# Where a head's row of forget-gate sums is loaded: into the score buffer itself, from a second DMA queue

**Profile.** How to read it: one execution, slowest core, us unless ns; L and a number is a source line. 1 busy time by engine, 2 the same in 40 slices (tenths; PEclk the granted TensorE clock), 3 DMA queues, 4 the chain that set the end, 5 groups by cost and what they waited for, 6 DMA issues and landing times.

```text
span 352.2 us, 5411 instructions; the slowest of 8 cores (346.1 to 352.2 us)
## 1 busy us (share of the span) xinstructions
PE 334.4 (95%) x2040; PEld 293.4 (83%) x2040; DVE 245.6 (70%) x449; ACT 212.1 (60%) x395; POOL 0.2 (0%) x4
## 2 busy tenths in 40 slices
PE   8799999999999789999999999999999996997995
PEld 7788999998988578888988988999898885875665
DVE  2718465766698789846654784566649887898895
ACT  3768766646565578436550672456347756678892
POOL 0000000000000000000000000000000000000000
PEclk9899999999999999999999999999999999899999
DMA  7999715425473876133431564225263728899941
GB/s 184 309 335 317 231 56 137 141 76 149 121 204 113 211 219 190 52 90 119 146 124 30 194 195 118 63 61 183 88 206 83 243 106 254 222 282 306 343 151 60
DMA packets 29001, 59.13 MB, mean 168 GB/s; under 512 B 3328, under 2 KB 3968, under 8 KB 28976
## 3 DMA queue, kind: packets, MB, share of 16 engines
q1 hardware_dynamic: 28976, 58.79, 54.5%
HBM read 58.19 MB, written 0.59 MB: 167 GB/s over the span
## 4 chain that ended last, share of the span: by engine, by line
PE 84%; DMA 8%; DVE 3%; ACT 2%; issue 1%; SPq 1%
PE pj L631 20%; PE pj L644 17%; PE pj L641 17%; DMA w_raw<-w 6%; PE pv L850 4%; PE tp L653 3%; PE pj L638 3%; PE pj L635 3%; PE pj L751 3%; PE sc L825 2%; DMA x_raw<-xq 2%; PE sc L826 2%; PE sc L631 2%; DVE w_l L1098 2%; PE sc L644 1%
## 5 line engine op out<-in xcount | busy, mean ns | idle before, releaser
L1098 DVE TENSOR_TENSOR w_l<-w_raw,w_h 128x512 fp32r<-128x512 f32 (+1 forms) x152 | 99.3, 686 | 31.6 <-ACT w_h L857 30.9
L857 ACT ACTIVATE w_h<-w_raw 128x512 fp32r<-128x512 f32 (+1 forms) x152 | 89.9, 626 | 32.5 <-DMA w_raw<-w 31.5
L631 PE MATMUL pj<-w_h,x_hl 128*128 128x256 f32 (+2 forms) x248 | 78.3, 316 | 3.2 <-ACT x_hl L930 2.1
L644 PE MATMUL pj<-w_l,x_hl 128*128 128x256 f32 (+2 forms) x228 | 70.2, 308 | 0.0
L641 PE MATMUL pj<-w_h,x_hl 128*128 128x256 f32 (+2 forms) x228 | 70.0, 307 | 0.0
L631 PEld LDWEIGHTS pj<-w_h,x_hl 128*128 128x128 f32 x248 | 47.7, 192 | 5.7 <-ACT x_hl L930 2.4
L631 PE MATMUL pj<-x_hl,w_h 128*128 128x512 f32 x120 | 47.8, 398 | 0.0
L644 PEld LDWEIGHTS pj<-w_l,x_hl 128*128 128x128 f32 x228 | 43.4, 190 | 2.7 <-DVE w_l L1098 0.6
L641 PEld LDWEIGHTS pj<-w_h,x_hl 128*128 128x128 f32 x228 | 43.6, 191 | 1.8 <-issue 0.2
L644 PE MATMUL pj<-x_hl,w_h 128*128 128x512 f32 x92 | 35.9, 390 | 0.0
L641 PE MATMUL pj<-x_hl,w_l 128*128 128x512 f32 x92 | 35.9, 390 | 0.0
(11 more groups left out here) (206 smaller groups left out, 593.4 us busy)
## 6 DMA issues: line engine op xcount, KB each, us to landing
w_raw<-w SPq DMA_DIRECT2D x148, 256.0 KB, 3.8
cb<-c_scratch SPq DMA_DIRECT2D x16, 512.0 KB, 4.9
tok<-x_tok SPq DMA_DIRECT2D x8, 512.0 KB, 12.3
x_raw<-xq SPq DMA_DIRECT2D x8, 256.0 KB, 8.1
x_raw<-xq SPq DMA_DIRECT2D x4, 512.0 KB, 14.9
w_raw<-w SPq DMA_DIRECT2D x3, 272.0 KB, 7.9
gpost_b<-g_post SPq DMA_DIRECT2D x1, 512.0 KB, 9.5
x_own<-x_tok SPq DMA_DIRECT2D x1, 512.0 KB, 10.9
```

Source lines behind the costliest of these rows:

```text
L631: pe.matmul(dst, a_h, b_h, start=start, stop=False)
L644: return pe.matmul(dst, a_h, b_l, start=False, stop=stop)
L857: return act.activation(dst, src, ACT.Copy, scale=scale)
L1098: dve.tensor_tensor(slot_at(w_l, m), slot_at(w_raw, m), f32(slot_at(w_h, m)), ALU.subtract).then_inc(w_lo, 1)
```

**Old kernel.**

| what | before |
|---|---|
| two timed runs | 352.85 us and 367.52 us, median 360.19 us |
| profiled execution, its own time | 353.85 us |
| its span on the slowest core | 352.2 us (the cores: 346.1 to 352.2) |
| TensorE busy | 334.4 us, 95% of the span |
| VectorE busy | 245.6 us, 70% |
| ScalarE busy | 212.1 us, 60% |
| GpSimd busy | 0.2 us, 4 instructions |
| DMA queue q1 | 28,976 packets, 58.79 MB, 54.5% of 16 engines |

**Computes.**

```python
hn = rms_norm(x, norm_pre)
q, k, v, z_attn, f_logit, u_pool, z_pool = split(hn @ w_in)
log_f = log_sigmoid(f_logit + b_f)
c = cumsum(log_f, axis=1)                       # one row of 1024 for each of 16 heads
for each head, each block of 128 queries:
    s = q @ k.T * head_dim ** -0.5 + c[queries, None] - c[None, keys]
    pr = softmax(where(causal, s, -inf))
    o = pr @ v
attn = o * silu(z_attn)
pool = multi_scale_pool(u_pool) * silu(z_pool)
h = x + rms_norm(concat(attn, pool) @ w_out, norm_post)
out = h + sigmoid(h @ w_pg) * (p @ w_pe)
```

**Patch.** There are now two buffers `e_sb`, used by turns, and no buffer `cb`: the row of head n is loaded into `e_sb[n % 2]`, and `shift n` reads it from there and writes the shifted scores over it. GpSimd, which issued no loads before, issues the sixteen rows. It waits for the stored sums once, and from head 2 on for the end of `turn n-2`, the last reader of that buffer. SyncE's waits for `shift n-1` and VectorE's waits for `turn n-1` go away. The places of `cload` in the list have no more effect than their order.

```diff
--- before.py
+++ after.py
@@ -349,8 +349,8 @@
         k_st = [sb("k_st0", [P, 2, S], F32R)]
         k1_region = place[0]
         k_st.append(sb("k_st1", [P, 2, S], F32R))
-        e_sb = sb("e_sb", [P, S])
-        cb = sb("cb", [P, S])
+
+        e_sb = [sb("e_sb0", [P, S]), sb("e_sb1", [P, S])]
         q_region = place[0]
         q_st = sb("q_st", [P, HEADS, 2, P], F32R)
         pt_region = place[0]
@@ -445,7 +445,7 @@
         x_in = [[sem(f"x_in{j}_{c}") for c in range(len(X_CHUNKS[j]))] for j in range(XPARTS)]
         w0_in = [sem(f"w0_in{n}") for n in range(V0_SLOTS)]
         w_in = [sem(f"w_in{j}") for j in range(RING + LATE_RING)]
-        cb_in = sem("cb_in")
+        cb_in = [sem("cb_in0"), sem("cb_in1")]
         gpost_in, xown_in = sem("gpost_in"), sem("xown_in")
         p_in = sem("p_in")
         c8_stored = sem("c8_stored")
@@ -587,13 +587,6 @@
 
                     sp.wait_ge(c8_ready, 1)
                     sp.dma_start(c8_dram, c8[:]).then_inc(c8_stored, 16)
-                elif e == ("cload", 0):
-                    sp.wait_ge(c8_stored, 16)
-                    sp.dma_start(cb[:], c8_dram[0:1, :].broadcast_to([P, S])).then_inc(cb_in, 16)
-                elif e[0] == "cload":
-                    n = e[1]
-                    sp.wait_ge(s_shifted, n)
-                    sp.dma_start(cb[:], c8_dram[n:n + 1, :].broadcast_to([P, S])).then_inc(cb_in, 16)
                 elif e == ("late", 0):
                     done(sp, LAST_X)
                     sp.dma_start(p_raw[:], p_own).then_inc(p_in, 16)
@@ -834,7 +827,7 @@
                     for q in range(2):
                         if n:
                             pe.wait_ge(t_lo, 2 * (n - 1) + q + 1)
-                        turn_blocks(tp[:, 4 * q:4 * q + 4], [e_sb[:, b * P:(b + 1) * P] for b in range(4 * q, 4 * q + 4)])\
+                        turn_blocks(tp[:, 4 * q:4 * q + 4], [e_sb[n % 2][:, b * P:(b + 1) * P] for b in range(4 * q, 4 * q + 4)])\
                             .then_inc(t_ready, 1)
                 elif e[0] == "values":
                     n = e[1]
@@ -974,7 +967,7 @@
                     n = e[1]
                     s = slice(n % 2, n % 2 + 1)
                     act.wait_ge(s_shifted, n + 1)
-                    act.activation(e_sb[:], e_sb[:], ACT.Exp, bias=neg_max[:, s], scale=-1.0, accum_out=den[:, n:n + 1])\
+                    act.activation(e_sb[n % 2][:], e_sb[n % 2][:], ACT.Exp, bias=neg_max[:, s], scale=-1.0, accum_out=den[:, n:n + 1])\
                        .then_inc(e_done, 1)
                 elif e[0] == "turned":
                     n = e[1]
@@ -1006,6 +999,17 @@
                     act.activation(mix_ssq[:, 2:3], mix_ssq[:, 2:3], ACT.Sqrt, bias=eps_sb[:], scale=1.0 / D)\
                        .then_inc(mix_rms, 1)
                     act.activation(warm[:, 1:2], eps_sb[:], ACT.Tanh)
+
+        @block.gpsimd
+        def _(pool):
+            for e in SCRIPT:
+                if e[0] == "cload":
+                    n = e[1]
+                    if n == 0:
+                        pool.wait_ge(c8_stored, 16)
+                    if n >= 2:
+                        pool.wait_ge(t_ready, 2 * (n - 1))
+                    pool.dma_start(e_sb[n % 2][:], c8_dram[n:n + 1, :].broadcast_to([P, S])).then_inc(cb_in[n % 2], 16)
 
         @block.vector
         def _(dve):
@@ -1189,11 +1193,8 @@
                     n = e[1]
                     s = slice(n % 2, n % 2 + 1)
                     dve.wait_ge(s_ready, n + 1)
-                    dve.wait_ge(cb_in, 16 * (n + 1))
-                    if n:
-                        dve.wait_ge(t_ready, 2 * n)
-
-                    dve.tensor_tensor_reduce(e_sb[:], sc[:], cb[:], -SCALE, 3e38, ALU.add, ALU.min, neg_max[:, s])\
+                    dve.wait_ge(cb_in[n % 2], 16 * (n // 2 + 1))
+                    dve.tensor_tensor_reduce(e_sb[n % 2][:], sc[:], e_sb[n % 2][:], -SCALE, 3e38, ALU.add, ALU.min, neg_max[:, s])\
                        .then_inc(s_shifted, 1)
                 elif e[0] == "zs":
                     g = e[1]
```

**Predicted.** The prediction took TensorE to bound the kernel where the change acts, busy for all 140.00 us from 150 to 290 us. From the profiled 353.85 us it summed -1.0 - 1.0 + 0.6 to 352.5 us, range 347 to 359 us.

**Effect.** The edit cost 0.89% of the run time.

| | before | changed |
|---|---|---|
| median of all timed runs | 353.09 us (12 runs, 351.42 to 368.42) | 357.7 us (13 runs, 354.27 to 371.49) |
| ratio to before | | 1.0089, 95% interval 1.0054 to 1.0125 |
| profiled execution, its own time | 353.85 us | 354.26 us |
| span of the slowest core | 352.2 us | 352.5 us |
| mean span of the 8 cores of the profiled execution | 349.2 us | 350.5 us |

The changed kernel is slower by 0.9%. The ratio is taken from the runs in which all cores kept nearly the same clock, and so it is smaller than the ratio of the two medians. The two profiled executions differ by 0.4 us only: that of before took longer than nine of its twelve timed runs, and that of after was as short as the shortest of its thirteen. So the slowest cores of the two profiles must not be set against each other.

The account below looks back on a forecast made before the run.

Parts of the forecast that it names:

- The row itself is not waited for: Before the sixteen shifts VectorE idled 4.2 us, all for the scores, so the second buffer takes nothing from the path.
- The tightest head, 11: Head 11's buffer is free at 241.7 us, its scores start at 249.99 us, and the row takes 4.9 us to land.
- SyncE's 18.5 us of waiting behind shifts: Three SyncE waits, at most 7.4 us each, go; a following weight load helps only where TensorE lacks weights.
- Row 3 leaves the stretch of 118 to 127 us: TensorE idles 2.1 us there; a 512 KB row goes some 10 us ahead, and half is counted, -1.0 us.
- Row 15 moves ahead of the stretch of 303 to 318 us: DMA engines are 0.96 busy there; the last row's 2.1 us of traffic moves ahead, half of it worth -1.0 us.
- The queue of its own costs 0.6 us: Sixteen transfers on their own queue share the engines with weight loads they used to follow in order: estimated +0.6 us.

**Why the prediction was wrong.**

It forecast 352.5 us, a gain of 0.4%, with 0.73 for no change over 2%. The kernel became slower by 0.89% (ratio 1.0054 to 1.0125). Its median of 357.7 us lies inside the range of 347 to 359 us, and the change is under 2%, but the direction was wrong.

**The main cause.** The rows left the places behind the weight loads where TensorE did not feel them. The changed kernel issues a row as soon as its buffer is free, and that put row 3 ahead of a group of 8 weight loads near 107 us, and row 15 ahead of 10 near 290 us. The loads behind them land later, ScalarE splits them later, and TensorE waits. With two buffers and all waits as in the changed kernel, but the rows issued by SyncE where it issued them before, the kernel was level with the kernel before (353.23 us against 352.54 us, ratio 0.9998, interval 0.9976 to 1.002). With all sixteen rows issued by SyncE at the places of the changed kernel (early), and nothing else changed, it was slower by 1.0% (0.58% to 1.42%). With rows 3 and 15 alone moved to their early places it was slower by 0.49% (interval 0.30% to 0.68%): the ten weight loads behind row 15 took 8.1 us to land in place of 6.2, and TensorE was idle for 1.96 us from 300 to 313 us in place of 0.42. The other fourteen rows were not tried one by one.

**The row itself is not waited for.** Right. In the changed kernel, too, VectorE waited before its shifts for the scores alone, 2.8 to 4.2 us on a core. The tightest head, 11, had its row in time. So the second buffer could bring nothing, and the run with the rows back where SyncE issued them shows that it cost nothing either.

**SyncE's 18.5 us of waiting behind shifts takes nothing from the path.** Right in the mechanism. The waits went, and two weight loads left 6.0 and 3.1 us earlier (issued near 213 us before), at a time at which TensorE was busy almost without a gap (idle for 0.03 us from 150 to 290 us before, 0.05 us after, means of 8 cores).

**Row 3 leaves the stretch of 118 to 127 us and goes 10 us ahead, worth -1.0 us.** This is the first step that failed, in its sign. The prediction saw that the row would go "next to other weight loads", and counted half of the idle time as gain instead of asking which loads stood there. TensorE needed those sooner: the three loads behind the row took 5.4 us in place of 3.5. Mean idle time over 8 cores rose by 1.62 - 0.64 = 1.0 us from 105 to 120 us, and fell by 0.2 us from 120 to 130 us, where the gain of 1.0 us had been expected.

**Row 15 moves ahead of the stretch of 303 to 318 us, worth -1.0 us.** The second step that failed. The DMA engines were 0.96 busy in that stretch, and from this the prediction took that 2.1 us of traffic less would help. But the weights that TensorE uses from 300 us on are loaded from 290 us on, and there the row now came first. Those ten loads took 8.5 us in place of 5.9, 2.6 us more; 512 KB take 2.1 us at 250 GB/s. Idle time from 300 to 313 us rose by 1.0 us and fell by 0.7 us from 313 to 330 us: the traffic taken out of the later stretch did come back there, but only in part. A busy share says how full the engines are, not whose transfer is waited for.

**The queue of its own costs 0.6 us.** The figure came from no row, and the term was mis-sized in both directions, by place. With the rows at their early places the queue costs nothing that shows: 1.0089 from GpSimd and 1.010 from SyncE. With the rows at the places of the kernel before (late) it costs 0.7%, about 2.5 us: 1.0069 from GpSimd, 0.9998 from SyncE. On one queue a row issued behind the loads left them alone; on a queue of its own it could hold them up. A load issued 0.7 us ahead of such a row took 6.9 to 7.9 us to land on three cores, where it had taken 4.0 to 4.8 us, and TensorE stood idle for 2.3 to 3.4 us behind it; on the other five cores the load took 3.3 to 4.4 us. The Trainium skill, page "DMA: Bandwidth & Descriptors", section "Issuing engines are not separate DMA queues", says that transfers from the sync, scalar and gpsimd engines run on the same 16 DMA engines and interleave, and that issuing from several saves only sequencer time. The trace agrees that the two share the engines: of the 16 signals of the load that took 7.9 us, twelve came within 3.7 us, and the last four with the end of the row. Its section "Queues, rings and completion order" says that each DMA engine goes round its queues packet by packet; no run here looks at single packets.

**What the sum left out.** It added durations on one core, and the time is that of the slowest of eight. Over the executions that the comparison rests on, the mean core went from 349.4 to 350.8 us, the slowest core from 351.3 to 354.0 us (means over 21 executions of the kernel before, on another chip than the changed kernel's, and 8 of the changed kernel). So about half of the 2.7 us is spread between cores. The stalls are of unequal length, and some are followed by a stretch at the lower clock level. That stretches at 1.2 GHz occur is not new: between 292 and 298 us one of 3.4 or 6.8 us begins on six of the eight profiled cores of the kernel before, and one begins near 295 us on six of the changed kernel, at an idle time of 3.0 us that all cores of both have. New are one of 3.41 us on core 1 from 115 us on and two from 312 us on; each costs about 1.7 us, an estimate from half of its length. An estimate of what the lower level adds to the slowest core, its span times one less its mean granted clock, goes from 4.2 to 5.2 us over the same executions, 1.0 of the 2.7 us. With the rows at the late places but from GpSimd, it is 6.0 us, 1.8 of the 2.2 us by which the slowest core was longer. That the stalls cause these drops was read from the traces and not tested by a run.

**What to carry to other kernels.**

Before a transfer is moved to "as early as its buffer is free", list the loads that will stand behind it, and when the bounding engine needs each; an early start for data that nobody waits for is paid by whoever is waited for. A place behind the urgent loads on their own queue was a cheap form of priority here, and the second queue gave it up (0.7%). Read a saturated stretch by the loads that end its waits, which may have been issued 10 us before it, and not by its busy share.

**What the runs showed of the hardware that was not expected.**

A weight load of 256 KB that took 4.0 us with a row of 512 KB queued behind it took 7.9 us on the same core with that row on GpSimd's queue, issued 0.7 us later. Being issued first gave no precedence across the two queues, though not everywhere: the same load was late on three cores of eight, and there for one to four of its 16 signals alone, while the others came on time. A load is usable when its last signal has come, so one late part of sixteen cost TensorE 2.3 to 3.4 us. Issuing a row kept GpSimd for 0.53 us. With the rows at the same places the row landed in a median of 5.5 us from GpSimd (3.7 to 9.6, all cores) and of 5.0 us from SyncE (3.4 to 8.3), so the software queue by itself was 0.5 us slower. Moving two transfers of 512 KB by 8 and 10 places among 148 loads, with all traffic the same, moved the time of a kernel whose TensorE is 95% busy by 0.5%.
